# Two-layer mixer block: attention values computed feature-major in two column halves, shared-key heads paired

## The chip, the cores and the metric

The kernel runs on one core of a Trainium2 chip. The metric is the device time of one execution in microseconds. Beside it stands a profile of one execution. The engines are named as in the profile: PE is TensorE (PEld its weight loads), DVE is VectorE, ACT is ScalarE, POOL is GpSimd, SP is SyncE, which here only issues transfers.

## The reference

The program is a chain of four layers over 512 tokens of width 1024, in float32: two of a first block (a gated delta rule, a dilated attention, each with a gated feed-forward part) and two of a second block. The change touches the mixing sublayer of the second block alone, which runs once in each of its two layers. Its core is:

```python
o_a = neighbourhood_attention(heads(qa, 6), heads(ka, 6), heads(va, 6), ka_x, va_x, rpb)
o_b = spatial_gating(jax.nn.gelu(zb), w_s, b_s, g_sgu)
o_c = gqa_latent(q_c, k_c, heads(vc, 2), kc_x, vc_x)     # 6 query heads, 2 key heads
y = merge_groups(o_a, o_b, o_c, g_out) @ w_o             # each group RMS-normed, times g_out
```

Head width is 64. Group a (6 heads, 384 features) attends, for each of 4 blocks of 128 queries, to 256 latent keys of a window, with a bias, and to 256 context keys. Group b (256 features) is a gating product. Group c (6 query heads, 384 features; three heads share one key and value head) attends to all 512 latent and 256 context keys. In the first of the two layers the 256 context tokens have queries too (two blocks of 128), which attend to the 256 context keys. Softmax is exact: maximum, exponential, sum, division.

## The kernel before

Everything is scheduled by hand: each engine has a program in Python, and a wait on another engine's result is a semaphore wait at a count from a book. Layers of the second block are numbered l = 0 and l = 1 here. One mixing sublayer ("mix") stands between the input projections and the output projection (`pe_o`, products at L507 to L509). Products elsewhere are done in three passes of high and low halves and keep TensorE busy; in the mix all matmuls are float32.

**Steps.** `mix_steps` (L3134) makes a list of steps, each of one or two jobs (heads). For group a each step has a pair of heads and one block of queries: 12 such local steps in each layer, 512 keys wide, and in layer 0 six more for the context queries, 256 wide. Group c follows: in layer 0 six context steps of two heads, 256 wide, and in both layers 24 steps of one head, 768 keys wide. That makes 48 steps in layer 0 and 36 in layer 1.

**Pipeline.** `pe_attention` (L1359) runs for step n: side work, the scores of step n (L1364, query tile stationary, heads of a pair in the two halves of the rows), the transposes of the exponentials of step n-2 through L403 (one for each 128 keys of a head, four to a PSUM bank), and the value products of step n-3 (L392): the turned probabilities, 128 keys by 128 queries, are stationary and the value tile of 64 columns moves, so the output has queries on the partitions. PSUM's eight banks are one ring. ACT copies the first bank of each head's turned probabilities to SBUF and then computes the exponentials with their sums (L412 for all of it); DVE adds the bias and takes the maximum (L1409) or takes the maximum alone (L1403), negates it (L1414), copies the rest of the turned probabilities (L1424), and divides each head's output by its sum (L1436, L1439).

**Side work.** The same loops carry: the gating (L3061 to L3073 on DVE, L3094 on PE); in layer 0 the modulation rows of the next layer (`pe_mod` L1488 with 32 stationary columns in each of four column groups, `dve_mod` L1503 to L1512), one chunk every third step from step 12; the norms of the groups once a group is complete (`act_group` L3100: squares with sums over the features of each token block, then a logarithm and an exponential; `dve_group` L3116 scales); the transposes back to feature-major (`pe_back` L3123, `act_back`), and for group c the same by blocks of tokens (`act_third`, `dve_third` L3172, `pe_third`, `act_third_out`); and the split of the result into a rounded high part on POOL (L3194, L3252) and a low part on DVE (L3199, L453). n1 is the step at which the norm of groups a and b begins: step 21 in layer 0, step 15 in layer 1. After the last step, the output projection begins; in layer 0 its first statistic (L1089) waits for constants that POOL builds (L995 to L1031) once `third rstd` of the last block is there.

`tp` is the helper with L403, `mm` that with L392, `activate` that with L412, `pe_keep_busy` that with L398.

## Time and profile before

| | us |
|---|---|
| median of 3 runs | 3434.24 |
| lowest, highest | 3433.84, 3436.61 |
| the profiled execution's own time | 3435.35 |
| its span in the trace | 3433.5 |
| mix of layer 0, first score matmul to first product of the output projection | 206.7 (1778.0 to 1984.7) |
| mix of layer 1, likewise | 145.6 (2826.0 to 2971.6) |
| PE busy over the span | 3340.9 (97%) |
| DVE, ACT, POOL busy | 1622.6, 1169.9, 332.8 |

Times in the trace count from the start of the span. Rows of PE are records: a float32 matmul that is not a transpose leaves two records, a transpose leaves one. A row that merges several gives the time from the first start to the last end; since matmuls are pipelined, a record's own duration is longer than its share, and the distance from one row's start to the next row's start is what it costs.

### The profile page before, as it was taken

How to read it: one execution, taken by the hardware profiler on the slowest of the kernel's cores; microseconds unless marked ns; L12 is line 12 of the kernel's file. 1: busy time of each engine (PE TensorE's matmuls, PEld its weight loads, DVE VectorE, ACT ScalarE, POOL GpSimd, SP SyncE). 2: the span in 40 equal slices, each digit the busy share in tenths (PEclk: the TensorE clock that was granted, in tenths of full speed). 3: DMA queues.
4: the chain of work that ended last, by engine and by line, in shares of the span. 5: the costliest groups of instructions: out<-in, count | busy, mean ns of one | idle time of the engine just before them, and what ended most of it. 6: DMA issues, size and time to landing. Idle time of an engine off the chain costs nothing.

```text
span 3433.5 us, 43010 instructions
## 1 busy us (share of the span) xinstructions
PE 3340.9 (97%) x18154; PEld 2757.9 (80%) x18154; DVE 1622.6 (47%) x2778; ACT 1169.9 (34%) x2014; POOL 332.8 (10%) x566
## 2 busy tenths in 40 slices
PE   7999999999999999999999999999999999999999
PEld 5887978887888878887887677888887787777886
DVE  5747544444543554354237645433444426544444
ACT  6547332222443522222236533211112336432212
POOL 1101000000210010001000014100001301021000
PEclk9999999999999999999999999999999999999999
DMA  3102032232226323222224421222111222012421
GB/s 134 50 25 74 1 98 74 94 127 86 77 75 232 135 101 108 74 74 84 74 73 158 166 74 49 74 74 74 43 32 68 47 62 84 25 50 86 136 74 37
DMA packets 190545, 282.02 MB, mean 82 GB/s; under 512 B 18952, under 2 KB 121864, under 8 KB 190224
## 3 DMA queue, kind: packets, MB, share of 16 engines
q1 hardware_dynamic: 188176, 272.19, 23.6%
q10 hardware_dynamic: 2176, 7.08, 0.6%
q8 instruction: 143, 2.34, 0.3%
q14 instruction: 50, 0.41, 0.0%
HBM read 274.01 MB, written 2.10 MB: 80 GB/s over the span
## 4 chain that ended last, share of the span: by engine, by line
PE 89%; ACT 4%; DVE 3%; POOL 2%; issue 1%; DMA 1%; ACTq 0%; DVEq 0%; POOLq 0%; SPq 0%
PE ps L789 10%; PE ps L791 10%; PE ps L790 10%; PE ps L507 6%; PE ps L508 6%; PE ps L509 6%; PE ps L820 5%; PE ps L821 5%; PE ps L822 5%; PE ps L403 4%; PE ps L392 3%; PE ps L1364 3%; PE ps L582 2%; PE ps L583 2%; PE ps L584 2%; ACT U L412 1%
## 5 line engine op out<-in xcount | busy, mean ns | idle before, releaser
L412 ACT ACTIVATE R<-ring 128x2048 fp32r<-128x2048 f32 (+4 forms) x285 | 401.7, 1421 | 1005.0 <-PE ps L791 352.1
L789 PE MATMUL ps<-R,R 128*128 128x512 f32 (+1 forms) x1760 | 651.6, 370 | 8.5 <-DVE R L1277 3.8
L790 PE MATMUL ps<-R,R 128*128 128x512 f32 (+1 forms) x1760 | 648.9, 369 | 0.0
L791 PE MATMUL ps<-R,R 128*128 128x512 f32 (+1 forms) x1760 | 648.8, 369 | 0.0
L507 PE MATMUL ps<-R,R 128*128 128x512 f32 (+1 forms) x1016 | 399.3, 393 | 19.5 <-DVE ringlo L603 10.6
L789 PEld LDWEIGHTS ps<-R,R 128*128 128x128 f32 x1760 | 332.5, 189 | 69.7 <-DVE R L1277 4.5
L508 PE MATMUL ps<-R,R 128*128 128x512 f32 (+1 forms) x1016 | 382.7, 377 | 0.0
L509 PE MATMUL ps<-R,ringlo 128*128 128x512 f32 (+1 forms) x1016 | 382.0, 376 | 0.0
L791 PEld LDWEIGHTS ps<-R,R 128*128 128x128 f32 x1760 | 332.4, 189 | 55.6
L790 PEld LDWEIGHTS ps<-R,R 128*128 128x128 f32 x1760 | 332.5, 189 | 54.6
L725 DVE TENSOR_TENSOR R<-ring,R 128x2048 fp32r<-128x2048 f32 x88 | 203.8, 2317 | 304.4 <-ACT R L412 304.3
L820 PE MATMUL ps<-R,R 128*128 128x512 f32 (+1 forms) x880 | 327.9, 373 | 0.9 <-DVE X L3527 0.9
L603 DVE TENSOR_TENSOR ringlo<-ring,R 128x1024 fp32r<-128x1024 f32 (+3 forms) x153 | 176.6, 1163 | 315.5 <-ACT R L412 315.4
L821 PE MATMUL ps<-R,R 128*128 128x512 f32 (+1 forms) x880 | 324.6, 369 | 0.0
L822 PE MATMUL ps<-R,R 128*128 128x512 f32 (+1 forms) x880 | 324.4, 369 | 0.0
L412 ACT ACTIVATE U<-ps 128x512 f32<-128x512 f32 (+4 forms) x332 | 174.4, 544 | 364.1 <-PE ps L403 216.8
L851 DVE TENSOR_TENSOR U<-SQ,ps 128x512 f32<-128x512 f32 (+1 forms) x110 | 69.5, 632 | 405.8 <-PE ps L791 380.2
L507 PEld LDWEIGHTS ps<-R,R 128*128 128x128 f32 x1016 | 195.2, 192 | 75.5 <-issue 14.8
L508 PEld LDWEIGHTS ps<-R,R 128*128 128x128 f32 x1016 | 195.5, 192 | 35.8 <-issue 4.6
L509 PEld LDWEIGHTS ps<-R,ringlo 128*128 128x128 f32 x1016 | 195.0, 192 | 35.5
L864 POOL CAST R<-U 128x512 fp32r<-128x512 f32 (+1 forms) x110 | 63.1, 573 | 1428.6 <-DVE U L851 1428.6
L820 PEld LDWEIGHTS ps<-R,R 128*128 128x128 f32 x880 | 166.3, 189 | 36.4 <-issue 7.6
(285 smaller groups left out, 4822.4 us busy)
## 6 DMA issues: line engine op xcount, KB each, us to landing
ring<-in_w_mod SPq DMA_DIRECT2D x24, 2048.0 KB, 8.1
ring<-in_ffn_w_in SPq DMA_DIRECT2D x44, 1024.0 KB, 12.1
ring<-in_w_ffn_in SPq DMA_DIRECT2D x44, 1024.0 KB, 12.3
ring<-in_ffn_w_out SPq DMA_DIRECT2D x10, 2048.0 KB, 7.9
ring<-in_w_ffn_out SPq DMA_DIRECT2D x10, 2048.0 KB, 8.3
ring<-in_dil_w_in SPq DMA_DIRECT2D x9, 2048.0 KB, 7.8
ring<-in_gdn_w_in SPq DMA_DIRECT2D x8, 2048.0 KB, 8.8
ring<-in_w_o SPq DMA_DIRECT2D x6, 2048.0 KB, 8.3
```

Of the source, the lines that this page charges most:

```text
L412: return act.e.activation(o, i, fn, **kw)
L507: pe.e.matmul(ps[:, 0:x.n], hi[:, k, :], x.hi[k], start=(k == 0), stop=False)
L508: pe.e.matmul(ps[:, 0:x.n], hi[:, k, :], x.lo[k], start=False, stop=False)
L509: return pe.e.matmul(ps[:, 0:x.n], lo[:, k, :], x.hi[k], start=False, stop=(k == p.kt - 1))
L603: dve.e.tensor_tensor(p.pick(ring_lo[i]), p.pick(ring[i]), hi, SUB).then_inc(*dve.done("w lo", p.tag, p.n))
L725: dve.e.tensor_tensor(WI[p][1], ffn_in_half(tag, c, p, ring), WI[p][0], SUB).then_inc(*dve.done("wi lo", tag, c, p))
L789: pe.e.matmul(ps, w[0], x[0], start=(k == 0), stop=False)
L790: pe.e.matmul(ps, w[0], x[1], start=False, stop=False)
L791: t = pe.e.matmul(ps, w[1], x[0], start=False, stop=(k == 7))
L820: pe.e.matmul(ps[:, 0:n], w[0], x[0], start=(k == 0), stop=False)
L821: pe.e.matmul(ps[:, 0:n], w[0], x[1], start=False, stop=False)
L822: t = pe.e.matmul(ps[:, 0:n], w[1], x[0], start=False, stop=(k == 1))
```

## The change

It rewrites the mix and what hangs on its layout:

- **Values.** The value tile (128 keys by 64 features) is now stationary and the turned probabilities move (128 queries). The first head of a step writes partitions 0 to 63 and the second 64 to 127 of one bank, in turn, key tile by key tile. The output is feature-major. A fifth kind of matmul (L1449) turns the reciprocal sums into rows of the same bank: they are stationary, broadcast to 64 columns, and the identity moves. DVE copies that 128x128 row block to SBUF and multiplies (`dve_out`).
- **Shared-key heads in pairs.** The 24 one-head steps of group c become 12 steps of two heads (768 keys each). Their scores take three PSUM banks as one stretch of 1536 columns, in two halves (`pe_wide_scores`), alternating between banks 0 to 2 and 3 to 5; while such steps run, all other allocations come from banks 6 and 7 (`PS.limit(6, 7)`). Maximum and exponential take 768 columns in one instruction. ACT copies the first and third bank of turned probabilities, DVE the second. 48 steps become 36, and 36 become 24.
- **Local steps.** DVE copies the second head's turned probabilities, ACT the first head's; one DVE instruction negates both maxima, one takes both reciprocals. ACT computes the exponentials of step n-1 (before: of step n) ahead of the copies.
- **Norms.** Groups a and c need no transposes back. Their squares are summed over the partitions by matmuls with ones (`pe_local_sum`, `pe_third_sum`), the reciprocal root comes as a full tile (`act_local_rstd`, `act_third_rstd`), and DVE scales (`dve_local`, `dve_third`). Group b keeps its way (`act_gated_norm`, `pe_back` for k = 3 and 4). The group c norm goes block by block, three matmuls of 128 columns after each three steps.
- **Order.** The modulation chunks start at step 3 instead of 12. The splits of the first two weight pieces of the output projection stand at the last two iterations; `w_o` is loaded in three transfers for each half, with its rows for group c in the new order.

The core of the diff:

```diff
+    def take_at(self, slots, *name):
+        before = [self.held[s] for s in slots]
+        for s in slots:
+            self.held[s] = name
+        self.slot[name] = slots[0]
+        return before
...
+        def pe_wide_scores(tag, n, half):
+            jobs = step_jobs(tag, n)
+            if half == 0:
+                for before in PS.take_at((3 * (n % 2), 3 * (n % 2) + 1, 3 * (n % 2) + 2), tag, n, "score"):
+                    if before:
+                        pe.wait_ge(*at("ps", *before))
+            for e, i in ((1, 0), (0, 1)) if half else ((0, 0), (1, 1)):
+                q, k, off = jobs[e].parts[i]
+                off += jobs[e].w * e
+                if (e, i) == (0, 1):
+                    pe.wait_ge(*at("score half", tag, n))
+                t = pe.e.matmul(three_banks(tag, n, "score")[:, off:off + k.shape[1]], q, k, start=True, stop=True)
+            t.then_inc(*pe.done("score" if half else "score half", tag, n))
...
+        def pe_values(tag, m):
+            jobs, P = step_jobs(tag, m), attn_p(tag, m)
+            ps = bank(tag, m, "value")
+            for c in step_chunks(tag, m):
+                pe.wait_ge(*at("p", tag, m, c))
+            n = len(jobs[0].values)
+            for i in range(n):
+                for e, job in enumerate(jobs):
+                    o = job.w * e + 128 * i
+                    pe.e.matmul(ps[64 * e:64 * e + 64, 0:128], job.values[i], P[:, o:o + 128], start=(i == 0),
+                                stop=(i == n - 1))
+            pe.wait_ge(*at("rden", tag, m))
+            for e in range(2):
+                t = pe.e.matmul(ps[64 * e:64 * e + 64, 128:256], stats(m, e)[:, 3:4].broadcast_to([128, 64]), ident,
+                                start=True, stop=True)
+            t.then_inc(*pe.done("value", tag, m))
...
+                chunks = list(step_chunks(tag, n - 2)) if 0 <= n - 2 < n_steps else []
+                if n < first_wide(tag):
+                    side(n)
+                    pe_scores(tag, n)
+                    for c in chunks:
+                        pe_turned(tag, n - 2, c)
+                    if n >= 3:
+                        pe_values(tag, n - 3)
+                else:
+                    if n == first_wide(tag):
+                        PS.limit(6, 7)
+                    for c in chunks[:1]:
+                        pe_turned(tag, n - 2, c)
+                    if n < n_steps:
+                        pe_wide_scores(tag, n, 0)
+                    for c in chunks[1:2]:
+                        pe_turned(tag, n - 2, c)
+                    pe_values(tag, n - 3)
+                    if n < n_steps:
+                        pe_wide_scores(tag, n, 1)
+                    side(n)
+                    for c in chunks[2:]:
+                        pe_turned(tag, n - 2, c)
+                if chunks:
+                    pe.mark("l read", tag, n - 2)
+            PS.limit()
...
+        def dve_attention(tag, side):
+            n_steps = len(MIX[tag])
+            for n in range(n_steps + 3):
+                m = n - 2
+                if 0 <= m < n_steps and n >= first_wide(tag) and len(step_chunks(tag, m)) > 1:
+                    dve_copied(tag, m, 1)
+                if n >= first_wide(tag):
+                    dve_out(tag, n - 3)
                 side(n)
...
+        def dve_out(tag, j):
+            o, ps, row = MIX[tag][j].out, PS.of(tag, j, "value"), MIX["row"][j % 2]
+            dve.wait_ge(*at("value", tag, j))
+            if j > 1:
+                dve.wait_ge(*at("out", tag, j - 2))
+            dve.e.tensor_copy(row, ps[:, 128:256]).then_inc(*dve.done("rden row", tag, j))
+            dve.wait_ge(*at("rden row", tag, j))
+            x, r = (z if len(o.shape) == 2 else z.rearrange("p (r c) -> p r c", r=8) for z in (ps[:, 0:128], row))
+            dve.e.tensor_tensor(o, x, r, M).then_inc(*dve.done("ps", tag, j, "value"))
+            dve.mark("out", tag, j)
...
+        def act_attention(tag, side, behind_exp):
+            n_steps = len(MIX[tag])
+            for n in range(n_steps + 3):
                 side(n)
+                chunks = list(step_chunks(tag, n - 2)) if 0 <= n - 2 < n_steps else []
+                if len(chunks) == 3:
+                    act_copied(tag, n - 2, 0)
+                if 1 <= n <= n_steps:
+                    act_exp(tag, n - 1)
+                if 1 <= len(chunks) < 3:
+                    act_copied(tag, n - 2, 0)
+                behind_exp(n)
+                for c in chunks[2:]:
+                    act_copied(tag, n - 2, c)
...
+        def act_local_squares(l, s, ready):
+            act.wait_ge(*ready)
+            for k in range(3):
+                activate(MGv[s][2][:, k, :], RAW[s][:, k, :], ACT.Square).then_inc(*act.done("local square", l, s, k))
+        def pe_local_sum(l, s):
+            ps = bank("local", l, s)
+            for k in range(3):
+                pe.wait_ge(*at("local square", l, s, k))
+                t = pe.e.matmul(ps[:, 0:NS2[s]], ones, MGv[s][2][:, k, :], start=(k == 0), stop=(k == 2))
+            t.then_inc(*pe.done("sum", "local", l, s))
...
+        def pe_third_sum(l, i):
+            ps = bank("third", l, i)
+            pe.wait_ge(*at("square", "third", l, i))
+            for j in range(3):
+                t = pe.e.matmul(ps[:, 0:128], ones, hs4(SQ.of("third", l, i), j), start=(j == 0), stop=(j == 2))
+            t.then_inc(*pe.done("sq read", "third", l, i))
+            pe.mark("sum", "third", l, i)
...
             def side(n):
                 if n in gate:
                     act_gating(l, *gate[n])
                 if n == n1:
-                    act_group(l, 1, at("step", tag, n - 1))
+                    act_gated_norm(l, at("step", tag, n - 1))
+                    for s in range(2 - l):
+                        act_local_squares(l, s, at("step", tag, n - 1))
+                if n in third_:
+                    act_third_square(l, third_[n])
+                if n in splits:
+                    act_split(o_pieces(l)[splits[n]], WHO[l])
+            def behind_exp(n):
                 if n == n1 + 1:
-                    act_group(l, 2, at("step", tag, n - 1))
+                    for s in range(2 - l):
+                        act_local_rstd(l, s)
                 if n in back:
                     act_back(l, back[n])
                 if n in third_:
-                    act_third(l, third_[n])
-                if n in third_back:
...
         def o_splits(l):
 
-            n = len(mix_steps(l)[0])
-            return {n - 2: 0, n: 1}
+            n = len(MIX["mix", l])
+            return {n - 1: 0, n: 1}
```

### What moves in the order

PE, a local step of layer 1, in the kernel before: L1364 are the scores, L403 the transposes, L392 the value products; `U` is the working buffer, `KC` holds the constants (the identity).

```order
L1364 MATMUL ps<-U 128x256 x4
L403 MATMUL ps<-KC,U 128x128 [waits act_result,dve_result]
L403 MATMUL ps<-KC,U 128x128 x3
L403 MATMUL ps<-KC,U 128x128 [waits act_result,dve_result]
L403 MATMUL ps<-KC,U 128x128 x3
L392 MATMUL ps<-U 128x64 [waits act_result,dve_result]
L392 MATMUL ps<-U 128x64 x3
L392 MATMUL ps<-U 128x64 [waits act_result]
L392 MATMUL ps<-U 128x64 x3
```

The same step after the change; L1423 are the scores, L434 the transposes, L1445 the values (64 output partitions each), L1449 the rows of reciprocals.

```order
L1423 MATMUL ps<-U 128x256 x4
L434 MATMUL ps<-KC,U 128x128 [waits act_result,dve_result]
L434 MATMUL ps<-KC,U 128x128 x3
L434 MATMUL ps<-KC,U 128x128 [waits act_result,dve_result]
L434 MATMUL ps<-KC,U 128x128 x3
L1445 MATMUL ps<-U 64x128 [waits dve_result,act_result]
L1445 MATMUL ps<-U 64x128 x7
L1449 MATMUL ps<-KC,U 64x128 [waits dve_result]
L1449 MATMUL ps<-KC,U 64x128
```

Eight value products stay eight, with 128 moving columns instead of 64, and two matmuls that wait for DVE's reciprocals follow them.

PE, group c, one step of one head in the kernel before.

```order
L1364 MATMUL ps<-U 128x512
L1364 MATMUL ps<-U 128x256
L403 MATMUL ps<-KC,U 128x128 [waits dve_result]
L403 MATMUL ps<-KC,U 128x128 x3
L403 MATMUL ps<-KC,U 128x128 [waits act_result]
L403 MATMUL ps<-KC,U 128x128
L392 MATMUL ps<-U 128x64 [waits dve_result,act_result]
L392 MATMUL ps<-U 128x64 x5
```

The first part of a step of two heads after the change; L1413 are the paired scores.

```order
L434 MATMUL ps<-KC,U 128x128 [waits act_result,dve_result]
L434 MATMUL ps<-KC,U 128x128 x3
L1413 MATMUL ps<-U 128x512 [waits act_result]
L1413 MATMUL ps<-U 128x256
L434 MATMUL ps<-KC,U 128x128 [waits act_result]
L434 MATMUL ps<-KC,U 128x128 x3
L1445 MATMUL ps<-U 64x128 [waits act_result]
L1445 MATMUL ps<-U 64x128 x11
L1449 MATMUL ps<-KC,U 64x128 [waits dve_result]
L1449 MATMUL ps<-KC,U 64x128
L1413 MATMUL ps<-U 128x512
L1413 MATMUL ps<-U 128x256 [waits pe_result]
```

The scores come in two halves between the turns and the values, and a third group of four turns follows.

ACT in layer 1 where the norms of groups a and b begin (n1 = 15), before: four squares with sums, then the small logarithm and exponential, then a copy of turned probabilities (`U<-ps` 128x512) and the exponentials of one head.

```order
L412 ACTIVATE U<-U 128x256 [waits dve_result]
L412 ACTIVATE U<-U 128x256 [waits act_result] x3
L412 ACTIVATE U<-U,KC 128x4 [waits act_result]
L412 ACTIVATE U<-U 128x4 [waits act_result]
L412 ACTIVATE U<-ps 128x512 [waits pe_result]
L412 ACTIVATE U<-ps,U 128x512 [waits dve_result]
L412 ACTIVATE U<-ps,U 128x256
```

The same place after the change.

```order
L443 ACTIVATE U<-U 128x256 [waits dve_result]
L443 ACTIVATE U<-U 128x256 [waits act_result] x3
L443 ACTIVATE U<-U,KC 128x4 [waits act_result]
L443 ACTIVATE U<-U 128x4 [waits act_result]
L443 ACTIVATE U<-U 128x512 x3
L443 ACTIVATE U<-ps 128x512 [waits pe_result]
L443 ACTIVATE U<-ps,U 128x768 x2
L443 ACTIVATE U<-ps 128x512 [waits pe_result] x2
```

Three squares of group a (`U<-U` 128x512, before four of 128x384 one iteration later) now stand ahead of the copy, and the exponentials are two of 768 columns.

## Rows read from the trace of the kernel before

**Rows 1.** Chain of waits, 1778 to 1985 (layer 0) and 2826 to 2972 (layer 1): shares by line.
```profile
by line: PE ps L392 28.5%; PE ps L1364 24.3%; PE ps L403 21.0%; PE ps L1488 10.6%; ACT U L412 7.2%; PE ps L3094 2.6%; DMA U<-in_rpb 1.5%; POOL U L3051 0.9%; PE ps L3132 0.6%; ACT L408 0.6%; DVE U L1439 0.6%; issue 0.5%; DVE U L1403 0.4%; DV
...
by line: PE ps L392 33.3%; PE ps L1364 27.9%; PE ps L403 20.4%; ACT U L412 8.8%; PE ps L3094 2.4%; DMA U<-in_rpb 2.3%; POOL U L3051 1.2%; PE ps L3132 0.9%; ACT L408 0.9%; issue 0.5%; DVE U L1409 0.5%; DVE U L1439 0.4%; PE ps L507 0.2%; DVE 
```
**Rows 2.** Layer 1, two stretches: length, busy PE, PEld, DVE, ACT, POOL; clock, DMA.
```profile
2826.00:2872.80 46.80, 45.64 (x383) 40.74 (x383) 31.36 (x131) 29.91 (x76) 11.06 (x7) 1.00 0.55 186
2872.80:2971.60 98.80, 97.81 (x631) 75.07 (x630) 64.23 (x209) 59.93 (x174) 4.70 (x8) 1.00 0.00 1
```
**Rows 3.** Timeline of PE, one local step of layer 1; columns: start, duration, engine, line, operation.
```profile
2852.76 1.13 PE L1364 MATMUL ps<-U 64*128 64x256 f32 x8
2853.83 1.09 PE L403 MATMUL ps<-KC,U 128*128 128x128 f32 x8
2854.76 1.90 PE L392 MATMUL ps<-U 128*128 128x64 f32 x16
2856.58 1.13 PE L1364 MATMUL ps<-U 64*128 64x256 f32 x8
```
**Rows 4.** Timeline of PE, one one-head step of group c.
```profile
1904.27 1.55 PE L1364 MATMUL ps<-U 64*128 64x512 f32 x4
1905.76 0.87 PE L403 MATMUL ps<-KC,U 128*128 128x128 f32 x6
1906.47 1.45 PE L392 MATMUL ps<-U 128*128 128x64 f32 x12
1907.85 0.69 PE L1364 MATMUL ps<-U 64*128 64x512 f32 x1
```
**Rows 5.** Timeline of PE in the first block: float32, 128 stationary and 128 moving columns.
```profile
159.83 1.06 PE L2022 MATMUL ps<-U 128*128 128x128 f32 x8
160.72 1.06 PE L2035 MATMUL ps<-U 128*128 128x128 f32 x8
```
**Rows 6.** Timeline of PE and its weight loads, one modulation chunk, four column groups.
```profile
1832.15 0.16 PEld L1488 LDWEIGHTS ps<-ring,SCT 128*32 128x32 f32 x8
1832.16 1.92 PE L1488 MATMUL ps<-ring,SCT 128*32 128x512 f32 x16
```
**Rows 7.** Timeline of PE and the clock around the stall of layer 0.
```profile
1867.70 0.44 PE L403 MATMUL ps<-KC,U 128*128 128x128 f32 x2 [3.03 <-ACT U L412]
1868.16 1.23 PE L392 MATMUL ps<-U 128*128 128x64 f32 x8
1869.32 3.43 PE L1488 MATMUL ps<-ring,SCT 128*32 128x512 f32 x16
...
1867.70:1872.68 4.98, 4.96 (x26) 1.85 (x26) 2.73 (x12) 2.04 (x8) 0.00 (x0) 0.66 0.01 3
```
**Rows 8.** Timeline of ACT, two of the squares with sums of the group norm.
```profile
1857.10 0.42 ACT L412 ACTIVATE U<-U 128x256 f32<-128x256 f32 x1 [0.26 <-DVE U L1439]
...
1857.64 0.42 ACT L412 ACTIVATE U<-U 128x256 f32<-128x256 f32 x1
```
**Rows 9.** Groups by form: busy and mean ns of one.
```profile
L1403 DVE TENSOR_REDUCE U<-ps 128x1 f32<-128x512 f32 x48 | 33.1, 690 | 19.4 <-PE ps L1364 19.1
L1403 DVE TENSOR_REDUCE U<-ps 128x1 f32<-128x256 f32 x72 | 29.8, 414 | 0.1
L1503 DVE COPY U<-ps 128x512 f32<-128x512 f32 x24 | 16.6, 692 | 47.3 <-PE ps L1488 47.2
L1821 DVE TENSOR_SCALAR U<-ps,U 128x128 f32<-128x128 f32 x32 | 8.9, 341 | 0.0
L412 ACT ACTIVATE U<-ps,U 128x512 f32<-128x512 f32 x48 | 32.8, 684 | 3.4 <-DVE U L1414 3.1
```
**Rows 10.** Timeline of DVE, a bias-and-maximum of one local step.
```profile
2853.93 0.69 DVE L1409 CUSTOM_DVE_ANT_1 U<-ps,U 128x512 f32<-128x512 f32 x1 [0.20 <-PE ps L1364]
```
**Rows 11.** Timeline of PE at the end of both mixes.
```profile
2966.22 1.55 PE L392 MATMUL ps<-U 128*128 128x64 f32 x12 [0.42 <-ACT U L412]
...
1998.08 0.41 PE L1089 MATMUL ps<-U 128*32 128x256 f32 x2 [4.16 <-POOL R L1031]
```

528 lines of the change are left out of this document (262 added, 266 removed).

## The prediction

> **What bounds the kernel now.** The busy shares of the page come first: PE is busy 97% of the span. The change touches only the two mixes, so I read the chain of waits of these two stretches [rows 1]: in both some three quarters of the chain are PE at three lines, the value products (28.5% and 33.3%), the scores (24.3%, 27.9%) and the transposes (21.0%, 20.4%); the other engines have 7 to 9% (ACT) or a per cent or two. The table by stretch says the same: in layer 1 PE works 45.64 of 46.80 us of the local steps and 97.81 of 98.80 us of group c, while DVE has 31.36 and 64.23, ACT 29.91 and 59.93 [rows 2]. So a step costs what its three PE groups cost, and I price the change by the distances between starts in PE's timeline. A local step is 1.07 (scores) + 0.93 (turns) + 1.82 (values) = 3.82 us [rows 3]. A one-head step is 1.49 + 0.71 + 1.38 = 3.58 us [rows 4]. Two things follow. The 16 value records of 64 moving columns take 0.114 us each; a record of 128 moving columns under the same 128x128 load takes 0.89/8 = 0.111 [rows 5]. So moving twice the columns would cost nothing: the loads set the pace. And four column groups do run side by side: 16 records of 512 columns end within 1.92 us, with all eight loads issued in 0.16 us [rows 6]; one after the other, at the pace of the scores (512 columns 0.43 us a record), they would take 6.9.
>
> **Terms of the sum.** Removed value products, added column halves: with both halves at work a pair of records (one each) moves 128 columns in 0.11 us, the pace of [rows 5]; a 64-column load each, half of the load that now sets that pace, needs no more. A group also pays a fixed part: the row-halved scores cost 1.07 for four rounds of 256 columns (4 x 0.215), so 0.20 is fixed [rows 3], and four column groups 1.92 - 4 x 0.43 = 0.20 as well [rows 6]. Local step: 8 rounds for 4 key tiles and 2 for the reciprocal rows, 10 x 0.11 + 0.20 = 1.30 for 1.82: rounded, -0.50, times 24 local steps, **-12.0**. The twelve steps of the context queries (256 keys, six rounds) come out even, 0.
>
> Here the Trainium skill speaks against the change. Its page "TensorEngine Tiling (Array Packing)", Key Properties, says that changing the tiling mode drains the engine. The 0.20 above is how the rows show such a thing; without it for the 48 value groups the sum would be 9.6 lower.
>
> Pairs: two one-head steps are 7.16 [rows 4]. A pair has two half score groups of 0.20 + 2 x 0.43 = 1.06 (the 512 columns of one head beside the 256 of the other), three turn groups of 4 x 0.11 + 0.05 = 0.49 [rows 3], and values of 14 x 0.11 + 0.20 = 1.74: 2.12 + 1.47 + 1.74 = 5.33. That is -1.83 for each of 24 pairs, **-43.9**, the bulk of the forecast. What must keep up in 5.33 us: DVE with two maxima over 768 columns (between 0.69 for 512 and 0.69 + 0.41 for 512 and 256 [rows 9]; I take 0.97), a copy of 512 columns 0.69, a row copy and a product of 128 columns at 0.34 each [rows 9], 3.5 in all; ACT with two exponentials of 768 columns (1.1 each, above the 0.68 for 512 [rows 9]) and two copies, 3.4. Both hide behind PE.
>
> Norms: some 60 transposes back at 0.11 go with their groups' ends, -7.0. Sums with ones cost full float32: per layer three matmuls of 512 columns for group a, 2 x 0.43 each [rows 4], 2.6, and 1.3 for the context tokens, 6.5 together; ten groups of three matmuls of 128 columns, 6 x 0.11, 6.7. Net **+6.2**.
>
> Where the norms begin: in layer 0 PE now waits 3.03 for ACT, and the modulation chunk behind it takes 3.43 in place of 1.92, at a granted clock of 0.66 of full speed in that stretch, which is between the 1.2 and the 2.4 GHz level [rows 6, 7]. With the shorter wait before it that is 5.4; the chunks have moved to earlier steps, and I leave 1.5 of it: -3.9. In layer 1 it is the opposite. ACT's block was four squares with a start every 0.54 us [rows 8] and two short functions; now three squares of 512 columns (each between 0.54 and the 0.68 of [rows 9]) stand with it ahead of the copy of a turned bank. That is 4.3 us, and the values behind it on PE's queue, then both remaining banks, wait for that copy: +4.3, and the clock falls as in layer 0, +1.7 (0.34 of 4.98 us [rows 7]), less 0.8 that PE idles there already. When the paired steps begin in layer 1, the copies of two local steps stand behind two exponentials each (0.68 apiece, so 0 to 2.8): +2.5. Together -3.9 + 5.2 + 2.5 = **+3.8**.
>
> Two banks: beside paired steps only banks 6 and 7 are left for turns, values, modulation and sums, and the side group waits for a bank that ACT or DVE must read first, one read of 0.69 at most [rows 9]. Thirteen such groups, from 0 to 9.0; nearer the low end, since the read starts before: 5 modulation groups at 0.4 and 8 others at 0.2, **+3.6**.
>
> Start and end: an exponential now waits for both heads' maxima, one bias-and-maximum of 0.69 more [rows 10], once per layer (+1.4). At the end PE waits 0.42 for the last turned copy [rows 11] and then has one step of two heads to drain: copies, a row copy, a product, norm, split; +1.2 and +1.8. The constants of layer 0's next part come from POOL once the last root is there and PE waits 4.16 for them [rows 11]; that root now goes by way of PE and ACT, +1.0. **+5.4**.
>
> DVE in local steps: it has 31.36 of 46.80 us in layer 1 [rows 2]. A copy of 0.69 and two 0.34 come in, two products of 64 columns and a few small ones go: +0.5 a step, 37.4 of 39.6 us. That is nearly full, **+1.0**.
>
> At nothing go the DMAs: the three transfers of each half of the output weights and the earlier modulation chunks are issued in stretches where the DMA engines are busy 0.55 and 0.00 of the time [rows 2], several steps ahead of their use; if that cover went, one landing would show as a wait of PE at its first product.
>
> Sum: -12.0 - 43.9 + 6.2 + 3.8 + 3.6 + 5.4 + 1.0 = **-35.9**. The profiled execution took 3435.35, so 3399.5; the median of the runs is 1.1 lower, which gives 3398. By layer: the mix of layer 0 from 206.7 to about 183, that of layer 1 from 145.6 to about 132.
>
> **Rivals.** *The column halves don't overlap.* Each head's 64-column load then waits for the other's matmul, and a round costs its load and its move one after the other, 0.22 for 0.11. A local value group is 2.44 (before: 1.82), a pair's 3.34. There are 24 x 10 + 24 x 14 = 576 rounds, 64.5 us: 3398 + 65 = 3463, slower than before. It decides from 0.06 us more per round, where the 35.9 are eaten up. Against it: the eight loads in 0.16 us while the first matmuls run, and 1.92 us for 16 records [rows 6]; but there each load is paid back by 512 moving columns, here by 128. Chance 0.08. The Trainium skill gives this rule: "TensorE: Matmul & The Clock Gate", Part 3, says that weight loads overlap matmuls in flight only when their row group differs, and column halves share all their rows; [rows 6] speaks against it, as the loads there all have 128 rows.
>
> *Two banks are too few.* If every pair step waits for one read of a bank before a group (ACT's copy in the shadow of the exponentials, some 0.7), 24 x 0.7 = 17 come back: 3415. For it: ACT's exponentials of 1.1 stand between its copies, and PE reaches a bank about every microsecond. Against it: 3.4 us of ACT in 5.3. Chance 0.18.
>
> *DVE becomes the bound of local steps.* It runs close to full there; 0.6 a step more, by waits within DVE's program that now also holds the turned copy which the values need, gives 24 x 0.6 = 14 minus the 1.0 counted: 3411. For it: 37.4 of 39.6; against it: the gating on DVE is in only some of the steps, and the others have slack. Chance 0.10. Both together would be near 3425; that is in these chances, and so are the 2 in 100 for no measurable difference.
>
> That the change doesn't do what it says is excluded: the order shows eight value matmuls of 64 partitions where eight of 128 stood, and pairs in group c.
>
> **How the numbers follow.** The sum's case has 0.64, with a range of its own of 3383 to 3409: below by 9.6 if the fixed part is not paid and by half of the stalls, above by 9.0 - 3.6 for banks and some us for stalls. The rivals have 0.18, 0.10 and 0.08. I forecast 3398, range 3379 to 3425: it takes in the two middle rivals and leaves out the third and the tails. A difference of 0.2%, 6.9 us, is about what a measurement of this kernel can tell from none. Faster 0.90, same 0.02, slower 0.08.
>
> **What would show it.** In the changed kernel's profile: a local value group about 1.3 us from start to next start, a pair's 1.7, a pair step 5.3; in layer 1 a wait of PE for ACT of about 4 us at step 15; the long wait of layer 0 under 1.5; DVE busy near 0.93 of the local steps of layer 1. The forecast is wrong if value records come 0.22 apart, if PE idles in each pair step, or if a local step is longer than 3.6 us.

## The result and the profile after

The changed kernel is 0.9987 of the kernel before (95% interval 0.9981 to 0.9993): 3432.28 us against 3435.74, medians of 20 runs each. The forecast was 3398 with a range from 3379 to 3425. So the change gains some 3 us where 36 were forecast, less than the 0.2% (6.9 us) that the prediction named as about the least that can be told from none; the interval still lies below 1. The profiled execution took 3433.01, with a span of 3431.2.

The first view to read is the two mixes of each kernel as whole stretches. Of the changed kernel (columns as in [rows 2]):

```profile
1776.10:1979.90 203.80, 184.37 (x1628) 117.04 (x1628) 131.40 (x365) 98.97 (x250) 21.21 (x22) 0.97 0.44 146
2821.46:2969.99 148.53, 134.22 (x1111) 93.59 (x1111) 90.17 (x235) 73.17 (x169) 17.57 (x15) 0.90 0.21 59
```

And of the kernel before:

```profile
1778.03:1984.73 206.70, 201.22 (x1476) 148.74 (x1476) 137.10 (x500) 117.66 (x350) 18.72 (x21) 0.99 0.42 145
2826.01:2971.57 145.56, 143.43 (x1012) 115.77 (x1012) 95.60 (x340) 89.84 (x249) 15.75 (x15) 1.00 0.18 61
```

Layer 0's mix is 2.9 us shorter and layer 1's 3.0 longer, so in these two profiles the mixes together are as long as before: 352.3 us. What lies outside them is 3081.3 us before and 3078.8 after; a second execution of the changed kernel has 3082.9 there, so a difference of 2 us outside the mixes tells nothing. But what fills the mixes differs. PE's busy time fell by 26.1 us (344.6 to 318.6) and the time in which it stands rose by the same, from 7.6 to 33.8 (stretch less busy time). And the granted clock of layer 1's mix fell from 1.00 to 0.90. The steady steps are not the cause, as PE's timeline shows. A local step of layer 1 (compare [rows 3]):

```profile
2850.88 1.13 PE L1423 MATMUL ps<-U 64*128 64x256 f32 x8
2851.94 1.09 PE L434 MATMUL ps<-KC,U 128*128 128x128 f32 x8
2852.97 1.09 PE L1445 MATMUL ps<-U 128*64 128x128 f32 x16
2853.89 0.39 PE L1449 MATMUL ps<-KC,U 128*64 128x128 f32 x4
2854.21 1.13 PE L1423 MATMUL ps<-U 64*128 64x256 f32 x8
```

The step is 3.33 us, and its value group with the reciprocals 0.92 + 0.32 = 1.24, for 1.82 before. A step of two heads of group c (for two of [rows 4]), from the scores' second half to the next:

```profile
2939.22 1.12 PE L1413 MATMUL ps<-U 64*128 64x512 f32 x4
2940.28 1.09 PE L434 MATMUL ps<-KC,U 128*128 128x128 f32 x8
2941.30 1.12 PE L1413 MATMUL ps<-U 64*128 64x512 f32 x4
2942.35 0.66 PE L434 MATMUL ps<-KC,U 128*128 128x128 f32 x4
2942.94 1.53 PE L1445 MATMUL ps<-U 128*64 128x128 f32 x24
2944.30 0.39 PE L1449 MATMUL ps<-KC,U 128*64 128x128 f32 x4
2944.61 1.12 PE L1413 MATMUL ps<-U 64*128 64x512 f32 x4
```

That is 5.39, where 5.33 was forecast. The time went where PE waits, and into what comes behind. PE in layer 1, the places where it waits over 2 us, with the first rows behind them:

```profile
2833.01 1.97 PE L434 MATMUL ps<-KC,U 128*128 128x128 f32 x8 [4.25 <-ACT U L443]
2834.91 1.71 PE L1423 MATMUL ps<-U 64*128 64x256 f32 x8
...
2877.91 1.98 PE L1445 MATMUL ps<-U 128*64 128x128 f32 x16 [2.40 <-ACT U L443]
2879.67 0.64 PE L1449 MATMUL ps<-KC,U 128*64 128x128 f32 x4
2880.24 2.07 PE L1413 MATMUL ps<-U 64*128 64x512 f32 x4
...
2898.43 2.83 PE L1445 MATMUL ps<-U 128*64 128x128 f32 x24 [4.11 <-ACT U L443]
```

Behind each, the same groups take nearly double: 2.07 for 1.12 with the scores, 2.83 for 1.53 with the values. The table by stretch for the two long ones:

```profile
2877.91:2890.37 12.46, 12.46 (x64) 8.14 (x64) 3.93 (x10) 2.47 (x5) 0.00 (x0) 0.50 0.00 1
2898.43:2911.51 13.08, 13.08 (x76) 8.92 (x76) 3.17 (x6) 4.66 (x10) 0.00 (x0) 0.51 0.00 0
```

PE is busy in all of both, at 0.50 of full speed, the 1.2 GHz level. About 6 us of each stretch is the clock (half of its length; an estimate). In the kernel before one wait of 3.03 had this behind it, and for less than 5 us [rows 7]. In layer 0 the changed kernel waits 3.46 at the start (0.87 before), three times 1.07 in context steps of group a, 4.39 where the norms begin, 1.97 where the paired steps begin, 1.19 near the end, and five waits of 0.5 to 0.9.

ACT shows why PE waits 4.11, where the norms begin in layer 1:

```profile
2893.64 0.42 ACT L443 ACTIVATE U<-U 128x256 f32<-128x256 f32 x1 [0.76 <-DVE U L1542]
...
2895.80 0.30 ACT L443 ACTIVATE U<-U,KC 128x4 f32<-128x4 f32 x1
2896.13 1.76 ACT L443 ACTIVATE U<-U 128x4 f32<-128x4 f32 x4
2897.80 0.57 ACT L443 ACTIVATE U<-ps 128x512 f32<-128x512 f32 x1
```

Four squares, two short functions and three squares of 512 (merged with the function in the third row) fill ACT from 2893.64 to 2897.80; only then comes the copy `U<-ps` that frees the bank, and PE's values start at 2898.43.

### The profile page after: what moved, and what is told of

Its sections match the earlier page's. It is cut to its first block, busy times and chain, and to the rows that moved or that the text cites. A ratio compares the mean times of both kernels' runs of the same rounds, so it can differ in the third digit from the quotient of the medians.

```text
span 3431.2 us, 43040 instructions
## 1 busy us (share of the span) xinstructions
PE 3310.0 (96%) x18412; PEld 2700.7 (79%) x18412; DVE 1613.2 (47%) x2546; ACT 1132.4 (33%) x1826; POOL 336.4 (10%) x567
## 4 chain that ended last, share of the span: by engine, by line
PE 88%; ACT 4%; DVE 3%; POOL 2%; issue 1%; DMA 1%; ACTq 0%; SPq 0%; POOLq 0%; DVEq 0%
PE ps L820 10%; PE ps L822 10%; PE ps L821 10%; PE ps L538 6%; PE ps L539 6%; PE ps L540 6%; PE ps L851 5%; PE ps L853 5%; PE ps L852 5%; PE ps L434 4%; PE ps L1445 2%; PE ps L613 2%; PE ps L615 2%; PE ps L614 2%; ACT U L443 2%; PE ps L1413 1%
## 5 line engine op out<-in xcount | busy, mean ns | idle before, releaser
L820 PEld LDWEIGHTS ps<-R,R 128*128 128x128 f32 x1760 | 332.5, 189 | 69.6 <-DVE R L1308 4.8
L822 PEld LDWEIGHTS ps<-R,R 128*128 128x128 f32 x1760 | 332.5, 189 | 55.6
L821 PEld LDWEIGHTS ps<-R,R 128*128 128x128 f32 x1760 | 332.4, 189 | 54.5
L443 ACT ACTIVATE U<-ps 128x512 f32<-128x512 f32 (+4 forms) x296 | 161.1, 555 | 341.7 <-PE ps L434 195.3
L538 PEld LDWEIGHTS ps<-R,R 128*128 128x128 f32 x1016 | 194.6, 192 | 76.1 <-issue 15.5
L539 PEld LDWEIGHTS ps<-R,R 128*128 128x128 f32 x1016 | 195.1, 192 | 35.7 <-issue 4.5
L434 PEld LDWEIGHTS ps<-KC,U 128*128 128x128 f32 (+4 forms) x1178 | 128.3, 139 | 87.5 <-ACT U L443 28.6
## 6 DMA issues: line engine op xcount, KB each, us to landing
ring<-in_w_mod SPq DMA_DIRECT2D x24, 2048.0 KB, 10.4
```

Source lines behind the costliest of these rows:

```text
L434: x = pe.e.transpose(o, i, ident[0:k, 0:k])
L443: return act.e.activation(o, i, fn, **kw)
L538: pe.e.matmul(ps[:, 0:x.n], hi[:, k, :], x.hi[k], start=(k == 0), stop=False)
L539: pe.e.matmul(ps[:, 0:x.n], hi[:, k, :], x.lo[k], start=False, stop=False)
L820: pe.e.matmul(ps, w[0], x[0], start=(k == 0), stop=False)
L821: pe.e.matmul(ps, w[0], x[1], start=False, stop=False)
```

## The experiments

Theory A: the change gives on PE about what was forecast, and it is eaten by waits on the queues of ACT and DVE and by the lower clock behind them. Its rivals stand with each run. "Mixes" are layer 0 and layer 1 of the profiled execution, from first score to first output product; "PE stands" is that length less PE's busy time, again for both layers; the ratio is to the kernel before on the same chip. The mixes come from one execution each, the ratio from all of them. That matters in layer 1: the changed kernel itself has 148.5 in one execution and 142.7 in another.

| kernel | mixes, us | PE stands | ratio (95%) |
|---|---|---|---|
| before | 206.7, 145.6 | 5.5, 2.1 | |
| changed | 203.8, 148.5 | 19.4, 14.3 | 0.9987 (0.9981 to 0.9993) |
| changed, again | 203.8, 142.7 | 19.4, 15.6 | 0.9985 (0.9977 to 0.9994) |
| filler in the waits | 208.6, 134.5 | 16.3, 4.0 | 0.9973 (0.9961 to 0.9986) |
| copy first in paired steps | 202.9, 136.9 | 18.6, 12.5 | 0.9961 (0.9946 to 0.9976) |
| squares spread | 197.6, 132.7 | 15.1, 10.4 | 0.9949 (0.9933 to 0.9965) |
| start | 199.9, 135.8 | 16.9, 12.5 | 0.9960 (0.9947 to 0.9974) |
| negation as reduction | 201.8, 143.4 | 18.5, 13.5 | 0.9976 (0.9967 to 0.9984) |
| gating behind | 200.2, 147.3 | 16.2, 14.9 | 0.9968 (0.9958 to 0.9979) |
| ACT copies both | 203.8, 139.1 | 19.4, 14.7 | 0.9980 (0.9970 to 0.9989) |
| values in series | 223.3, 159.2 | 19.2, 15.8 | 1.0089 (1.0072 to 1.0105) |
| all orders | 187.2, 126.7 | 8.1, 5.8 | 0.9893 (0.9878 to 0.9907) |
| all, and three late pieces | 190.5, 132.4 | 10.1, 9.1 | 0.9918 (0.9905 to 0.9931) |
| all, and the late square | 185.9, 128.8 | 7.3, 6.8 | 0.9887 (0.9870 to 0.9903) |

**Filler in the waits.** Nothing is taken away; matmuls whose result is overwritten stand in PE's queue at the waits.

```diff
-                pe_keep_busy((tag, m, "turn", c), 19)
+                pe_keep_busy((tag, m, "turn", c), 36 if tag[1] else 33)
...
+            fill_ = {(1, 10): 10, (1, 12): 17}.get((tag[1], m), 0)
+            for _ in range(fill_):
+                pe.e.matmul(three_banks(tag, m + 3, "score")[:, 1024:1152], ones, ident, start=True, stop=True)
             ps = bank(tag, m, "value")
+            if (tag[1], m) == (0, 18):
+                pe_keep_busy((tag, m, "value"), 18)
```

> Filler matmuls (ones by identity, results overwritten) fill PE's waits of the changed kernel: 14 and 17 more at the start of the two mixes, 18 before the values of step 18 of layer 0, 10 and 17 before the values of steps 10 and 12 of layer 1. No wait is taken away. Theory A (PE's idle stretches cost twice: the wait itself, and the lower granted clock after it): the mixes shorten by the slow stretches alone, about 10 us in layer 1 (203.8 and 148.5 before the filler, to about 201 and 138) and the whole to about 0.995 of the kernel before. Theory B (the clock is low there because of the paired steps' own half-array matmuls, not because PE stood still): the granted clock in 2878 to 2910 stays near 0.6 to 0.8 and the time does not change.

Layer 1 went from 148.5 to 134.5, at a clock of 1.00. PE stands 10.3 us less, and 88 more records (some 10 us) are work for nothing, so these 14.0 us are slow clock and hardly anything else. Against the changed kernel's other execution (142.7) they are 8.1, and the ratios say 4.8 us for the whole (0.9987 to 0.9973) with layer 0 4.8 longer, so some 10 for layer 1 (an estimate; the two intervals just overlap). That is a better figure than 14.0 for what filling the waits is worth. PE around the values that waited 2.40:

```profile
2879.83 1.95 PE L1440 MATMUL ps<-KC 128*128 128x128 f32 x16
2881.96 1.09 PE L1450 MATMUL ps<-U 128*64 128x128 f32 x16 [0.17 <-ACT U L443]
2882.88 0.39 PE L1454 MATMUL ps<-KC,U 128*64 128x128 f32 x4
2883.20 1.12 PE L1413 MATMUL ps<-U 64*128 64x512 f32 x4
```

The same values and scores at full speed: that the paired steps themselves hold the clock low (theory B) is refuted. In layer 0 one filler missed its place. It was written behind the wait for the bank, and the wait is that one:

```profile
1870.04 5.91 PE L429 MATMUL ps<-KC 128*128 128x128 f32 x36 [4.39 <-ACT U L443]
```

So the 4.39 stayed and the filler came on top, which is why layer 0 is 4.8 longer.

**The changed kernel again**, for a second profile.

> The changed kernel itself once more, for a second profile. The slow stretches of PE in layer 1 (12 us behind the wait of 2.40, 13 us behind the one of 4.11) are absent behind the first in the kernel where ACT copies both heads, although the wait is the same 2.41. If their length is fixed by the kernel, the mix of layer 1 is again 148.5 within 0.5; if the same waits sometimes bring them and sometimes not, it comes out anywhere from 139 to 149, with the same waits to 0.05 us, and layer 0's 203.8 within 1.

Layer 0 agrees to 0.02 us and the two waits in layer 1 are the same 2.40 and 4.11, but its mix is 142.7, not 148.5, though its first wait is 1.25 longer (5.50). The slow stretch behind the 2.40:

```profile
2879.44:2884.31 4.87, 4.87 (x32) 3.18 (x33) 0.58 (x2) 0.00 (x0) 0.00 (x0) 0.65 0.00 0
```

4.87 us in place of 12.46. And in the kernel where ACT copies both heads, PE runs on at full speed behind the same wait:

```profile
2877.78 1.09 PE L1445 MATMUL ps<-U 128*64 128x128 f32 x16 [2.41 <-ACT U L443]
...
2879.02 1.12 PE L1413 MATMUL ps<-U 64*128 64x512 f32 x4
```

So a wait has a price of its own and a clock price that varies from one execution to another: 12.5 us at half speed, 4.9 at 0.65, or nothing, for the same wait of 2.40. What decides it stays open. It also limits what one profile can say of layer 1: PE's busy time there is 134.2, 127.1 and 124.4 us in these three executions, which have the same matmuls and nearly the same waits.

**Copy first in paired steps.**

```diff
-                if len(chunks) == 3:
+                ahead = len(chunks) == 3 or (n > first_wide(tag) and len(chunks) > 0)
+                if ahead:
                     act_copied(tag, n - 2, 0)
```

> ACT copies the first bank of turned probabilities ahead of the exponentials from the second paired iteration on. Theory A (PE's wait of 2.40 us at the values of step 10 in layer 1 is for a bank: two banks are left, and the copy that frees one stands behind two exponentials on ACT that wait for DVE's maxima): that wait goes below 0.3, the slow stretch of 12 us behind it goes too, and layer 1's mix shortens by 7 to 9 us (148.5 to about 140). Theory C (the wait is for the maxima themselves, DVE being late): the wait stays near 2.4 or moves to the next group, and the mix stays within 1 us.

The 2.40 is gone and layer 1 is 11.6 shorter than in the first profile (5.7 than in the second); the ratio is 0.0026 lower, some 9 us, about wait and slow stretch together. So the wait was for a bank: with banks 6 and 7 alone left, the values of step 10 need the bank whose copy stood behind the two exponentials of step 12, which in turn waited for DVE's maxima. Theory C is out.

**Squares spread.** `act_gated_norm` and `act_local_squares` are taken apart and called from `behind_exp`; the core:

```diff
-                if n == n1:
-                    act_gated_norm(l, at("step", tag, n - 1))
-                    for s in range(2 - l):
-                        act_local_squares(l, s, at("step", tag, n - 1))
...
+                if n in gated_:
+                    act_gated_square(l, gated_[n])
+                if n in squares_:
+                    for s in range(2 - l):
+                        act_local_square(l, s, squares_[n])
+                if n == n1:
+                    act_gated_norm(l)
...
+            gated_ = {5 + 3 * i: i for i in range(len(mix_outs(l)))}
+            squares_ = {9: 0, 13: 1, 15: 2} if l else {12: 0, 18: 1, 21: 2}
```

> ACT's block of squares for the norms of groups a and b is taken apart: each square stands behind the exponentials of an iteration soon after its input is there, only logarithm, exponential and the last square stay at n1. Theory A (ACT's queue order makes PE wait 4.39 in layer 0 and 4.11 in layer 1): both waits go below 0.8, the slow stretch of 13 us in layer 1 goes, layer 0's mix shortens by 4 to 5 (203.8 to 199), layer 1's by 9 to 11 (148.5 to 138.5). Theory D (ACT has too little time left in these steps, so the squares cost PE wherever they stand): the 4 us come back as smaller waits in the steps where the squares now are, and the mixes stay within 2 us.

Both waits (4.39, 4.11) are gone and none above 0.45 has come in their place: 6.2 us less in layer 0, 15.9 in layer 1. Not all of the 15.9 is the edit's, since the slow stretch behind the wait of 2.41, which stayed, is absent in this execution as well; the ratio gives some 13 for both layers. ACT does the same work as before; only its place had cost. Theory D is out.

**Start.** Two edits: head by head in the first two steps, and the table load ahead of the first wait.

```diff
+                if n < 2:
+                    dve.wait_ge(*at("ps", tag, n, e, "score"))
+                    dve.e.tensor_reduce(stats(n, e)[:, 3:4], stats(n, e)[:, 0:1], AX, ALU.max, negate=True).then_inc(
+                        *dve.done(("top of first", "top")[e], tag, n))
...
-            act.wait_ge(*at("top", tag, n))
             for e, job in enumerate(step_jobs(tag, n)):
+                act.wait_ge(*at("top of first" if n < 2 and e == 0 else "top", tag, n))
...
+            if act.table != "log":
+                act.e.preload_act_table_set("natural_log_exp_and_others")
+                act.table = "log"
```

> At the start of each mix the maxima of the first two steps are negated head by head with a reduction (as in the kernel before) instead of both in one multiplication, the first exponential waits for its own head only, and ACT loads its table ahead of the first wait. Theory A: PE's first wait shrinks by the second head's bias and maximum (1.8), the slow negation (0.85) and the table load (1.28), from 3.46 and 4.25 to under 1, and the slow stretch behind it goes: 4 to 5 us less in each mix (203.8 to 199, 148.5 to about 144). Rival: the first wait is set by the bias transfers and POOL, and shrinks by less than 1.

The first wait is 0.93 in layer 0 and 1.42 and 0.93 in layer 1, and layer 0 gains 3.9, where 4 to 5 were expected. In layer 1 PE stands only 1.8 less; the rest of the 12.8 is clock, and part of it chance, as the slow stretch behind the 2.41 is absent here too. The ratio gives some 9 us for both layers.

**Negation as reduction.**

```diff
+            if n < 2:
+                dve.e.tensor_reduce(both_stats(n, 3), both_stats(n, 0).unsqueeze(2), AX, ALU.max, negate=True).then_inc(
+                    *dve.done("top", tag, n))
```

> The changed kernel with one instruction of DVE in another form in the first two steps of each mix: both heads' maxima are negated by a reduction over one element instead of a multiplication by -1. Nothing else moves. If the 1.02 us (0.17 elsewhere) of that multiplication is time it waits behind POOL's bias addition, which runs beside it, it falls to about 0.16 and PE's first wait by 0.85 in each mix (3.46 to 2.6, 4.25 to 3.4). If it is the latency of the accumulators it reads, nothing changes.

PE's first wait fell from 3.46 to 2.56 and from 4.25 to 3.44. DVE and POOL in the changed kernel, and DVE in this one:

```profile
2829.80 1.02 DVE L1509 TENSOR_SCALAR U<-U 128x2 f32<-128x2 f32 x1
...
2827.23 5.33 POOL L3174 TENSOR_TENSOR U<-U 128x768 f32<-128x768 f32 x3 [0.69 <-DMA U<-in_rpb]
```

```profile
2828.89 0.16 DVE L1510 TENSOR_REDUCE U<-U 128x2 f32<-128x2 f32 x1
```

Two elements per partition took 1.02 us as a multiplication and 0.16 as a reduction, while POOL added the bias in both. POOL's three additions end at 2829.04, 2830.80 and 2832.56; the multiplication of 1.02 ends at 2830.82 and the next one, of 0.52, at 2832.59, each as an addition ends. So the extra time belongs to this form beside POOL's work, not to the accumulators read. The Trainium skill, "SBUF — State Buffer", Who interferes with whom, says that a tensor_scalar can take the port pair that DVE shares with GpSimd and then blocks while the other holds it, and that a tensor_reduce on trn2 never does. Both runs agree with it.

**Gating behind.** `act_gating` is called from `behind_exp` instead of `side`.

> The gating's logarithm and exponential on ACT stand behind the attention's exponentials of their iteration instead of ahead. Theory A: in layer 0 the three waits of 1.07 come from ACT waiting there for DVE's statistics with the exponentials of a context step queued behind; they go to 0 and layer 0's mix shortens by 3.2 (203.8 to 200.6); layer 1 stays within 0.5 or loses a little clock noise. Rival: the waits come from DVE's maxima of the context step and stay.

The three waits of 1.07 are gone and layer 0 is 3.6 shorter: ACT had waited there for DVE's statistics with the exponentials of a context step behind it.

**ACT copies both.** `dve_copied(tag, m, 1)` goes from the local steps, and `act_copied(tag, n - 2, 1)` comes.

> The DVE copy of the second head's turned probabilities in local steps is undone: ACT copies both. In the changed kernel ACT then has 2 x 0.71 + 2 x 0.55 = 2.5 us of work in a local step of 3.34 and DVE is relieved of 0.69. Theory A (PE alone sets the local steps, DVE and ACT are both hidden): the mixes stay within 1 us. Rival F (DVE is close to its limit in local steps, which costs a little everywhere): 2 to 5 us less. Rival G (ACT's copy comes too late for the values): the local steps of layer 1 rise above 3.34.

Layer 0 is 203.8 as before, to 0.01 us, with the same waits: the DVE copy in local steps neither gives nor costs. Layer 1's 139.1 has the same waits too (2.41, 4.11, and one of 0.54 more), so what it is shorter by is put down to the clock's variation (0.96 granted for 0.90). The ratio can't be told from the changed kernel's.

**Values in series.**

```diff
-            for i in range(n):
-                for e, job in enumerate(jobs):
+            for e, job in enumerate(jobs):
+                for i in range(n):
```

> The value matmuls of the two heads stand one head after the other instead of in turn; all else equal. Theory A (the two column halves run side by side only when matmuls of the two heads alternate, and that is where 0.115 us per pair of records comes from): 16 value records take 1.84 instead of 0.92 and 24 take 2.76 instead of 1.36; 24 x 0.92 + 24 x 1.4 + 12 x 0.46 is 61 us, some of it hidden in the present waits: 45 to 61 us more than the changed kernel, ratio to the kernel before about 1.013 to 1.017. Rival (the loads alone set the pace, order does not matter): no change.

30 us more in the mixes, ratio 1.0089. A local value group with reciprocals takes 1.73 for 1.24 and a pair's 2.60 for 1.67. The first rows of such a group, and the scores behind it:

```profile
2872.28 1.25 PE L1445 MATMUL ps<-U 128*64 128x128 f32 x13
...
2874.01 1.13 PE L1423 MATMUL ps<-U 64*128 64x256 f32 x8
```

Less was lost than the 45 to 61 us expected, and the starts of the single records show why. In both orders there are two chains of records, each with a step of 0.109 us. In turn, the second chain starts 0.007 behind the first; in series it starts 0.49 behind, and from there the two run side by side. So one order overlaps the halves from the first record on and the other only over the rest, and with the other the change is a loss. That the second chain is the second head is read from the count of its records; the trace does not name it.

**All orders.** The four edits above (copy first, squares spread, start, gating behind) together.

> All the orders of ACT and DVE that are tried one at a time, together, on top of the changed kernel: the first bank of turned probabilities copied ahead of the exponentials in paired steps, the squares of the norms spread, the first exponential waiting for its own head's maximum, the table load ahead of that wait, the gating's logarithm behind the exponentials. Theory A (the change's gain on PE is there and is eaten by waits on ACT's and DVE's queues and the slower clock behind them): mix of layer 0 about 191 (203.8 less 6 for the norm, 3 for the gating, 3 for the start), of layer 1 about 125 (148.5 less 16 for the norm, 3 for the entry, 4 for the start), 37 us less than the changed kernel: about 3396 and 0.989 of the kernel before. Theory E (the waits are one resource, ACT, and removing one moves it to the next): less than half of that, 0.993 or above.

3398.26 us, 0.9893. The two mixes:

```profile
1776.25:1963.48 187.23, 179.13 (x1628) 115.58 (x1628) 129.61 (x367) 98.83 (x250) 21.29 (x22) 1.00 0.47 159
2805.53:2932.24 126.71, 120.87 (x1111) 84.59 (x1111) 89.10 (x237) 73.83 (x169) 17.63 (x15) 1.00 0.26 70
```

PE has the same 1628 and 1111 records as in the changed kernel and needs 300.0 us for them in place of 318.6, at a clock of 1.00 in both. So of the 38.4 us between the two profiles, 18.6 are clock and 19.8 waits. Theory E is out: the waits did not move on. By the ratios the four edits alone lower the time by 0.0026, 0.0038, 0.0027 and 0.0019, in sum 0.0110, and together by 0.0094 (some 32 us), so little of one is another's.

**All, and three late pieces.**

```diff
-                if n in third_:
-                    act_third_square(l, third_[n])
-                if n in splits:
-                    act_split(o_pieces(l)[splits[n]], WHO[l])
...
+                    if n == n_steps:
+                        PS.limit(0, 1, 2, 6, 7)
```

The square comes back in `behind_exp`, the split behind all copies.

> The kernel with all the orders together, and on top of it: the square of a block of group c and the weight splits on ACT stand behind the exponentials and copies instead of ahead, and after the last scores five banks instead of two are open to the turns and values. Theory A: PE's wait of 1.98 where the paired steps begin in layer 0 and those of 1.19 and 0.78 at both ends go or halve: 3 to 6 us less than that kernel, about 3393. Rival: the end is set by the chain of the last step itself (turns, copies, values), and only the first of the three goes: 2 us.

A miss: 3408.41, 10 slower. DVE shows the price of the late split; its low part of the weights waits for it and the maxima of the last step stand behind:

```profile
2927.15 1.23 DVE L634 TENSOR_TENSOR ringlo<-ring,R 128x1024 fp32r<-128x1024 f32 x1 [2.12 <-ACT R L443]
2928.29 1.81 DVE L1498 TENSOR_REDUCE U<-ps 128x1 f32<-128x768 f32 x2
2930.02 0.16 DVE L1550 RECIPROCAL U<-U 128x2 f32<-128x2 f32 x1
```

**All, and the late square**, with the splits back in their place.

> The kernel before this one in the row lost 10 us against the kernel with all orders, with two waits of 2.36 and 1.80 near both ends: DVE's low part of a weight piece waits for ACT's split of it, and the maxima stand behind it. Here the splits are back ahead of the copies, and only the square of a block of group c behind the exponentials and the five banks after the last scores remain. Theory A (the late splits alone made the loss): both waits go and the time is 3396 to 3398, 1 to 2 below the kernel with all orders, from the 1.98 where layer 0's paired steps begin. Rival (the late square, on which PE's sums wait with the turns and values queued behind them, made the 1.80): about 3401, with waits at the sums (L3312 or near) every third step or at the end.

3396.26, not to be told from the kernel with all orders. The wait of 2.36 is gone and was the splits'. The one of 1.80 stayed, at the sums of the square, so the late square made that one: both explanations held, each for its own wait. It gains 1.0 at the entry of layer 0 (1.98 to 0.98) and gives it back with 0.6 at each end (1.80 for 1.19) and 1.1 us of slower clock in layer 1. Both kernels beat the kernel before and the changed one.

## Why the prediction was wrong, point by point

The terms for PE's own work held to a tenth. What failed are the terms for its waits and for the slow clock behind them: 12.8 us in the sum, 44.7 measured.

- **Values in column halves.** Right: 1.24 for the forecast 1.30. The rival that the halves don't overlap did not occur; it priced a local value group at 2.44, and even in series one took 1.73. The Trainium skill, "TensorE: Matmul & The Clock Gate", Part 3, says that weight loads overlap matmuls in flight only when their row group differs. Both halves have the same rows here, and yet the second half's load starts at 2852.971, 0.005 behind the first half's matmul, which lasts 0.32; the measurement decides.
- **Pairs.** Right in sum, 5.39 for 5.33, but two terms were off and partly cancelled. The values came out lower, 1.67 for 1.74. The turns are slower: 1.02 for eight records instead of the 0.98 in the sum (0.93 in the local steps before), and 0.59 for four instead of 0.49. Behind a turn group of these steps there now stands one that halves the array (values in column halves, or scores in row halves), where the value products before used all of it. The Trainium skill, "TensorEngine Tiling (Array Packing)", Key Properties, says that changing the tiling mode drains the engine. That the tenth of a microsecond is this drain is a reading of the rows, which no run took apart; the prediction had counted 0.20 for it in the values alone.
- **PE's work as a whole.** It fell by 44.6 us (344.6 to 300.0 in the kernel with all orders), where the terms for values, pairs and norms had 49.7. Added up from each record's start to the next over both mixes, scores fell by 20.7 (20.6 in the sum), values with reciprocals by 38.3 (36.5), and the sums with ones cost 13.3 (13.2). The turns, with the transposes back that went, were to fall by 5.8 and rose by 2.6: that term is the miss. Slower turns in 24 local, 24 pair and 12 context steps (0.09, 0.14, 0.09) are 6.6 of these 8.4. Some 1.5 of the 44.6 is the kernel before's own slow clock, in the modulation chunk of [rows 7].
- **Where the norms begin, and the entry of the paired steps.** The step that failed most. The sum had -3.9 for layer 0, +5.2 and +2.5 for layer 1. The waits in layer 1 were sized well (4.11 for 4.3, 2.40 for up to 2.8), but layer 0's was 4.39 in place of 1.5 with its clock: I had moved the modulation chunks away and overlooked that the six squares of 256 and the squares of group a stand in one block ahead of its exponentials. And the clock was priced at 1.7 us for one stretch of 5 us [rows 7], where it came out at 12 and 13 us at half speed.
- **The start.** Failed too: +0.7 in each layer against 2.6 and 3.2 of wait, and slow clock behind it in both. I had counted the second maximum, and not that its bias comes from POOL 1.8 later, nor that the joint negation takes 1.02 beside POOL.
- **Local steps.** I had priced the later exponentials at nothing. In context steps of layer 0 they wait on ACT behind the gating's logarithm, three times 1.07. DVE is busy 16.19 of 17.69 us in the local steps of layer 1, 0.92, near the forecast 0.94, and it does not bind.
- **Two banks.** The rival with 0.7 per pair did not come: between entry and end, pair steps have no such wait. It came at the entry, 2.40 in layer 1; in layer 0 PE waits 1.97 there, which had no term of its own, and half of it was the square of a group c block ahead of the exponentials (0.98 with that square behind them).

In sum: PE's work -44.6 (forecast -49.7), waits +26.1, slow clock +18.6, together 0.1 in these two profiles; for the last two, 44.7 measured (38.8 by the changed kernel's second execution), the sum had 12.8 (3.8, 3.6, 1.0, and 5.4 less the 1.0 beyond the mix). That the kernel with all orders took 3398 is the forecast's size of the gain, and not the forecast's kernel.

## What to carry to other kernels

When an edit shortens the bound engine's steps, look at each place where another in-order engine has a block of side work, and count how long it takes until the one instruction behind it that frees a bank or feeds the bound engine. Price a wait of TensorE twice, once as a wait and once for the clock behind it, and fill it with work that is thrown away where the wait can't be moved: that alone gave 8 to 14 us in layer 1 here. Spread side work over the steps in which its inputs come; and before a piece is moved later on one engine, look which engine waits for it with what behind.

## What the runs showed of the hardware

- The slow stretch behind a wait has no fixed length. Behind the same wait of 2.40 it was 12.5 us, 4.9 us or absent, in different executions of kernels with the same PE instructions there. The kernel with all orders, without a wait over 2 us, had a clock of 1.00 in both mixes; the last kernel, without one too, 1.00 and 0.99.
- A multiplication of two elements per partition on DVE took 1.02 us while POOL added in SBUF, for 0.17 elsewhere, and ended as POOL's addition did; as a reduction 0.16.
- A turn group took 0.09 to 0.10 us more when the group behind it halves the array. Records of one column half come 0.109 apart; alternating the two halves matmul by matmul makes it 0.0575 a record (0.92/16), and one half after the other overlaps them only from 0.49 us on.
